# Expert stage: the hidden block ahead of the next weight copies, and ring places refilled piece by piece

### What does this kernel compute?

```python
def expert_block(xs):
    tok, g, e = xs
    xb = x_pad[tok]
    hb = jax.nn.silu(xb @ w_exp_gate[e]) * (xb @ w_exp_up[e])
    return (hb @ w_exp_down[e]) * g[:, None]
...
routed = jax.ops.segment_sum(yb.reshape(n_rows, D), row_tok, num_segments=T + 1)[:T]
shared = (jax.nn.silu(xf @ w_sh_gate) * (xf @ w_sh_up)) @ w_sh_down
return (shared + routed).reshape(B, S, D)
```

### What does the change do?

In each step VectorE multiplies the hidden block first and copies the next block's gate-up weights after it; ScalarE copies the down weights ahead of the block's output. The sync engine asks for A and B of the expert four further on as soon as A and B have been copied for the last time, ahead of telling of the next expert's halves, and for C once C has been copied. In the front stage the two scratch places are swapped, and the requests for experts 2 and 3 are split: each piece is asked for once what lay in it has been used.

```diff
-        h = raw[:, 3, 0:2, :].rearrange("p a n -> p (a n)").rearrange("p (t d) -> p t d", t=NT)
+        h = raw[:, 2, 0:2, :].rearrange("p a n -> p (a n)").rearrange("p (t d) -> p t d", t=NT)
...
-        sw = raw[:, 2]
+        sw = raw[:, 3]
...
-            sp.wait_ge(s_sp, 4)
-            sp.wait_ge(s_dn, 8)
-            fetch_expert(sp, io, r, 2, 2)
             sp.wait_ge(s_hst, 16 * NT)
             sp.wait_ge(s_turn, 2 * NT)
+            fetch_half(sp, io, r, 2, 2, 0)
+            fetch_half(sp, io, r, 2, 2, 1)
             sp.wait_ge(s_rt, NT)
             sp.wait_ge(s_cr, 1)
-            fetch_expert(sp, io, r, 3, 3)
+            fetch_down(sp, io, r, 2, 2)
+            sp.wait_ge(s_sp, 4)
+            fetch_half(sp, io, r, 3, 3, 0)
+            fetch_half(sp, io, r, 3, 3, 1)
+            sp.wait_ge(s_dn, 8)
+            fetch_down(sp, io, r, 3, 3)
...
+def fetch_half(sp, io, r, e, place, half):
+    for j, key in enumerate(("w_exp_gate", "w_exp_up")):
+        src = io[key][0].rearrange("e (h p k) f -> e h p (k f)", h=2, p=P)
+        sp.dma_start(r["raw"][:, place, half, 1024 * j:1024 * j + 1024],
+                     src[bass.ds(e, 1), half].rearrange("a p n -> p (a n)")).then_inc(r["s_raw"][half][place], 16)
+def fetch_down(sp, io, r, e, place):
     src = io["w_exp_down"][0].rearrange("e (k p) n -> e p k n", p=P)
     sp.dma_start(r["raw"][:, place, 2, :].rearrange("p (k n) -> p k n", k=2),
                  src[bass.ds(e, 1)].rearrange("a p k n -> p (a k) n")).then_inc(r["s_raw"][2][place], 16)
...
             relay(C, u, i)
+            if not last:
+                e = SLOTS * i + u
+                blocks = sp.value_load(r["ends"][0:1, bass.ds(e, 1)], min_val=1, max_val=BLOCKS)
+                for kind in (A, B):
+                    sp.wait_ge(s_cp[kind], blocks)
+                    fetch_half(sp, io, r, e + SLOTS, u, kind)
             if not (last and u == SLOTS - 1):
                 for kind in (A, B):
                     relay(kind, (u + 1) % SLOTS, i + (u + 1) // SLOTS)
             if not last:
-                blocks = sp.value_load(r["ends"][0:1, bass.ds(SLOTS * i + u, 1)], min_val=1, max_val=BLOCKS)
-                for kind in (A, B, C):
-                    sp.wait_ge(s_cp[kind], blocks)
-                fetch_expert(sp, io, r, SLOTS * i + u + SLOTS, u)
+                sp.wait_ge(s_cp[C], blocks)
+                fetch_down(sp, io, r, e + SLOTS, u)
...
             rows_copied(b + 1, u + 1)
+            down_weights(b, u, first)
             if not start:
                 copy_y(b, u, first, i)
-            down_weights(b, u, first)
...
-            gate_up_weights(b + 1, u + 1, first)
             dve.wait_ge(s_sg, b + 1)
             if not start:
                 dve.wait_ge(s_ht, b)
             nc.vector.tensor_tensor(h[:], g.ps[:, 2 + u % 2, P:F], sg[:], ALU.mult).then_inc(s_h, 1)
+            gate_up_weights(b + 1, u + 1, first)
```

More of the change, by code:

```diff
@@ L1413, in ffn_front_stage @@
         lists_f = m8.rearrange("p t a b -> p (t a b)")[:, 0:NB]
-        h = raw[:, 3, 0:2, :].rearrange("p a n -> p (a n)").rearrange("p (t d) -> p t d", t=NT)
-        w = raw[:, 3, 2, 0:KD * E].rearrange("p (k n) -> p k n", k=KD)
-        tmp = raw[:, 3, 2, KD * E:KD * E + NT * TOPK * E].rearrange("p (a e) -> p a e", e=E)
-        A = raw[:, 3, 2, KD * E:KD * E + (NT + 1) * E].rearrange("p (t e) -> p t e", e=E)
-        sw = raw[:, 2]
+        h = raw[:, 2, 0:2, :].rearrange("p a n -> p (a n)").rearrange("p (t d) -> p t d", t=NT)
+        w = raw[:, 2, 2, 0:KD * E].rearrange("p (k n) -> p k n", k=KD)
+        tmp = raw[:, 2, 2, KD * E:KD * E + NT * TOPK * E].rearrange("p (a e) -> p a e", e=E)
+        A = raw[:, 2, 2, KD * E:KD * E + (NT + 1) * E].rearrange("p (t e) -> p t e", e=E)
+        sw = raw[:, 3]
         blocks = xg.rearrange("p u d -> p (u d)")[:, 0:2 * TOPK * NB].rearrange("p (i k b) -> p i k b", i=2, k=TOPK)
@@ L1467, in _ @@
                              io[key][0].rearrange("(k p) n -> p k n", p=P)).then_inc(s_sw[i], 16)
-            fetch_expert(sp, io, r, 0, 0)
+            fetch_half(sp, io, r, 0, 0, 0)
+            fetch_half(sp, io, r, 0, 0, 1)
+            fetch_down(sp, io, r, 0, 0)
             for t in range(NT):
@@ L1471, in _ @@
                 sp.dma_start(r["h"][t * P:t * P + P, :], h[:, t, :]).then_inc(s_hst, 16)
-            fetch_expert(sp, io, r, 1, 1)
-            sp.wait_ge(s_sp, 4)
-            sp.wait_ge(s_dn, 8)
-            fetch_expert(sp, io, r, 2, 2)
+            fetch_half(sp, io, r, 1, 1, 0)
+            fetch_half(sp, io, r, 1, 1, 1)
+            fetch_down(sp, io, r, 1, 1)
             sp.wait_ge(s_hst, 16 * NT)
             sp.wait_ge(s_turn, 2 * NT)
+            fetch_half(sp, io, r, 2, 2, 0)
+            fetch_half(sp, io, r, 2, 2, 1)
             sp.wait_ge(s_rt, NT)
             sp.wait_ge(s_cr, 1)
-            fetch_expert(sp, io, r, 3, 3)
+            fetch_down(sp, io, r, 2, 2)
[4 more added lines that the diff above has]
+            fetch_down(sp, io, r, 3, 3)
         @block.gpsimd
```

### What did one profiled run look like?

One profiled execution on the slowest core, in us unless ns is written; L12 is line 12 of the kernel. 1 busy time (PEld: TensorE's weight loads), 2 busy tenths in 40 slices (PEclk: granted clock), 3 DMA queues, 4 the chain that ended last, 5 costly groups with the idle time before them and its releaser, 6 DMA issues. The chain is left out here.

```text
span 2063.7 us, 29262 instructions
## 1 busy us (share of the span) xinstructions
PE 1814.0 (88%) x9192; PEld 1226.4 (59%) x9192; DVE 935.8 (45%) x1480; ACT 772.1 (37%) x1290; POOL 473.7 (23%) x424
## 2 busy tenths in 40 slices
PE   7988998998788888989888865999899869999999
PEld 3864665676354444544444423676475558888887
DVE  4673664446733333333333326564556753323332
ACT  3222544422143544445344423453645532222221
POOL 0896991000022322323222302110011100000000
PEclk9999999999988998999999977998889989999999
DMA  8755552125189799899999762332110013231321
GB/s 296 188 166 162 154 143 62 60 86 212 71 303 374 282 374 381 314 376 354 402 400 382 279 258 75 88 82 58 41 36 21 11 52 113 91 122 62 102 88 75
DMA packets 171003, 371.36 MB, mean 180 GB/s; under 512 B 35741, under 2 KB 73068, under 8 KB 170672
## 3 DMA queue, kind: packets, MB, share of 16 engines
q1 hardware_dynamic: 151616, 326.45, 44.2%
q0 software_dynamic: 19312, 43.92, 6.7%
HBM read 353.90 MB, written 29.23 MB: 186 GB/s over the span
## 5 line engine op out<-in xcount | busy, mean ns | idle before, releaser
L2009 DVE COPY work_places<-exp_raw 128x2048 f32 x156 | 189.9, 1243 | 382.9 <-SPq L1846 261.5
L1923 PE MATMUL ps<-work_places,xgT 128*64 128x256 f32 x2464 | 329.9, 427 | 11.2 <-issue 8.8
L1923 PEld LDWEIGHTS ps<-work_places,xgT 128*64 128x64 f32 x2464 | 208.7, 154 | 109.6 <-issue 38.1
L1893 POOL DMA_INDIRECT y_rows<-exp_y,out_index x77 | 96.6, 1255 | 414.6 <-ACT exp_y L1984 403.3
L105 PE MATMUL ps<-h4T,w_up_parts 128*128 128x512 f32 x768 | 177.2, 393 | 5.4 <-DVE w_up_parts L111 5.4
L105 PE MATMUL ps<-w_down_parts,hidden_parts 128*128 128x512 f32 x768 | 174.4, 389 | 0.0
L105 PE MATMUL ps<-mix_hT,w_parts 128*128 128x512 f32 (+1 forms) x576 | 159.8, 432 | 9.8 <-DVE normed L3004 5.0
L105 PEld LDWEIGHTS ps<-h4T,w_up_parts 128*128 128x128 f32 x768 | 146.1, 190 | 36.3 <-ACT w_up_parts L165 5.7
L105 PEld LDWEIGHTS ps<-w_down_parts,hidden_parts 128*128 128x128 f32 x768 | 144.1, 188 | 29.9
L1976 ACT COPY work_places<-exp_raw 128x2048 f32 x77 | 146.4, 1901 | 25.4 <-issue 25.4
L1938 PE MATMUL ps<-work_places,exp_hT 128*64 128x512 f32 x616 | 150.8, 610 | 3.1 <-ACT exp_hT L1999 3.1
(11 more groups left out here) (441 smaller groups left out, 2954.1 us busy)
## 6 DMA issues: line engine op xcount, KB each, us to landing
exp_raw<-in_w_exp_gate SPq DMA_DIRECT2D x128, 512.0 KB, 6.4
exp_raw<-in_w_exp_up SPq DMA_DIRECT2D x128, 512.0 KB, 7.4
exp_raw<-in_w_exp_down SPq DMA_DIRECT2D x64, 1024.0 KB, 10.9
w_up_raw<-in_w_up SPq DMA_DIRECT2D x15, 1024.0 KB, 5.2
w_down_raw<-in_w_down SPq DMA_DIRECT2D x15, 1024.0 KB, 5.1
exp_raw<-y_rows SPq DMA_DIRECT2D x12, 1024.0 KB, 16.4
xg<-in_w_in SPq DMA_DIRECT2D x42, 256.0 KB, 3.4
gate_cols<-in_w_mod POOLq DMA_DIRECT2D x18, 512.0 KB, 4.6
```

The costliest lines, as they stand in the source:

```text
L1893: pool.indirect_dma_start(y_halves, bass.IndirectOffsetOnAxis(ap=oidx[:, u:u + 1], axis=0), y[:, u % 2, :], None, bounds_check=2 * TOPK * ...
L1923: mm = nc.tensor.matmul(g.ps[ROWS * n:ROWS * n + ROWS, 2 + u % 2, 0:F], xT[:, u % 2, k, ROWS * half:ROWS * half + ROWS], w[:, :, k, P * n: ...
L2009: nc.vector.tensor_copy(work[:, place(kind, u), :], piece_at(kind, e)).then_inc(s_cp[kind], 1)
```

### How fast was the old version?

| what | before |
|---|---|
| time, median of 3 runs | 2060.18 us (2058.96 to 2061.35) |
| profiled execution: time, span | 2065.52 us, 2063.7 us |
| PE, DVE, ACT busy over the span | 88%, 45%, 37% |
| first to last gate-up weight copy starts | 570.0 to 1189.8 us |
| DMA share 520 to 560 us, 560 to 600 us | 0.04, 0.79 |
| 600 to 750 us, three stretches of 50 us | 0.88, 0.85, 0.87 |
| 750 to 800 us | 1.01 |
| 800 to 900 us, two stretches | 0.88, 0.87 |
| 900 to 1150 us, five stretches | 0.98, 0.97, 1.02, 1.02, 0.93 |
| 1150 to 1200 us | 0.51 |

### Faster or slower?

New time over old: 0.9685, so faster.

The changed kernel takes 1997.21 us (median of 4 runs, 1990.73 to 1998.38) against 2060.76 us before (4 runs): a ratio of 0.9685, with a 95% interval of 0.9661 to 0.9708. That is 63.5 us faster, twice the 32 us forecast and outside the range of 2010 to 2046 us.

The account below looks back on a forecast made before the run. With the hidden-block wait gone, weight transfers were to bound the expert stage; 30 us from earlier refills and about 2 us from early requests gave 2060 - 32 = 2028 us, between 2010 and 2046 us.

Parts of the forecast that it names:

- TensorE's largest wait is for the hidden block, late because of the sync engine's standing in the wait for down copies: Expert blocks: 69.2 us of TensorE waits, expected nearly all to go; sync engine stood 372.2 us waiting for down-weight copies.
- Refilling two thirds of a place one block earlier wins most of the idle DMA time, 30 us: Expert stage: asking about one block earlier wins 30 us of idle DMA; repeats of an expert with full ring keep the rest.
- 46 us of idle DMA is all that can be won, and 32 us with the early requests is what comes: From 560 to 1180 us: about 571 us of transfers leave about 46 us of DMA idleness; total gain 32 us.
- The early requests for experts 2 and 3 are worth 2 us, as the ring is full then: Front stage: 6.3 MB, 15.6 us at 402 GB/s, moves partly into 520 to 560 us; gain about 2 us.
- The weights then become the limit: Expert blocks, once the hidden block needs no copy: weight transfers limit; DMA share 1.02 at the full 402 GB/s.
- A deeper queue of requests delays the gathers and makes the kernel slower: Row gathers and scatters: about 0.1 us for each of 77 blocks more than is won; 2068 us, chance of slower 0.05.

### Why was the prediction wrong in size and in cause?

**The main cause, as measured.** In the kernel before, one loop ran through four engines: the end of ScalarE's down copy released the sync engine; it issued five weight requests before it told VectorE of weights that had already landed (its own waits for landings come to 7.6 us in all); VectorE's copies ended too late for the hidden block, which stood behind them; TensorE waited, 2.6 us on average, and ran its next products at a lower clock; and ScalarE's next down copy stood behind the copy of the output, which waits for one of TensorE's products (103.8 us in 76 waits). The hidden block was late in 27 of the 77 steps, never in two in a row: in the step after a late one the slow products gave the copies time (done at 812.68 us, the activation only at 812.94). Two single reorderings each open the loop. With the down copy moved ahead of the output copy, and nothing else, the kernel took 1997.59 us, the time of the whole change (1997.21 us). With the hidden block moved ahead of the weight copies, and nothing else, it took 2007.94 us. All of the gain is thus to be had from swapping two operations on ScalarE.

**"TensorE's largest wait is for the hidden block, late because of the sync engine's standing in the wait for down copies": right.** The wait of 69.2 us is gone, and the way back through the down copy is shown by the kernel in which only the down copy moved (1997.59 us). What the prediction did not draw from it is that the down copy's own place is then a lever; the diff's two moved lines on ScalarE got no term.

**"Refilling two thirds of a place one block earlier wins most of the idle DMA time, 30 us": the step that failed.** With the refill put back and the other parts kept, the kernel took 1998.95 us, so the refill is not needed. Added alone to the kernel before it cost 1.1% (2080.07 us): one request and then four stand between the down copy and the next weight copies, 3.78 us in place of 3.19, and TensorE's waits grew from 69.2 to 82.6 us. DMA had not been idle for want of early requests; what fits all the runs is that it was idle because the loop held up the copies that empty the places.

**"46 us of idle DMA is all that can be won, and 32 us with the early requests is what comes": the size.** The shares gave nearly the right store of idleness, but not its limit on the gain. (The 571 us of transfers take in all of 1150 to 1200 us and leave 49 of the 620 us, not 46; the trace gives 49 too.) Of 49 us of idle DMA between the first copy and the last landing, 38 went, not 30; with ScalarE's order alone the share of that stretch is 0.99 of 558.5 us, so that about 43 went. A further 16 us of transfers moved ahead of it with the early requests, which leave DMA idle at the start of the stage. Two stretches had no term: from the last landing to the combination's first product 6.5 us less, and 5.8 us less in the rest, whose code is the same. No hidden block was late in the first of them; some 3 of its 6.5 us come from the last block, whose turned hidden block TensorE awaited 1.6 us in place of 3.1 and whose down product took 1.94 us in place of 3.55, and the others from where in a step the last weights landed. The rest of the kernel took 839.5 to 845.4 us over the eight profiled executions, so this last part isn't put down to the change.

**"The early requests for experts 2 and 3 are worth 2 us, as the ring is full then": nearly right.** With them put back the time was 2001.77 us, and the stage 5.9 us longer in the trace; the intervals of the two kernels overlap.

**"The weights then become the limit": borne out by the shares, but not as a wait for weights on their way.** Six of the seven changed kernels, with quite different orders, end with a DMA share of 0.99 to 1.01 over the 500 us from 600 us on, and stages of 587 to 597 us; the seventh is the one in which the loop stayed. The changed kernel moves 399 GB/s over these 500 us, against 361 before, and the highest stretches of 50 us have 409 GB/s. The Trainium skill's "Perfetto Trace Analysis", section Roofline, says that a core that works alone is bounded by its 16 DMA engines, at about 435 GB/s; no stretch of 50 us here goes above that. Yet in the changed kernel the sync engine waited for landings only 11.2 us in 4 waits, and VectorE waited 56.0 us in 24 waits for the sync engine to tell it of weights. TensorE's remaining 44.0 us of waits are thus mostly a late telling again (36.8 us, in 19 of 33 waits), now behind requests that themselves take longer to issue. These rows of the changed kernel show one such wait (start us, us, engine, line, operation [idle before <-releaser]):

```profile
775.47 1.65 SPq L1741 DMA_DIRECT2D exp_raw<-in_w_exp_gate  x1
...
779.93 1.03 SPq L1741 DMA_DIRECT2D exp_raw<-in_w_exp_up  x1
...
781.45 2.37 DVE L2025 COPY work_places<-exp_raw 128x2048 f32 x2 [3.70 <-SPq L1857]
...
782.82 3.67 PE L1939 MATMUL ps<-work_places,xgT 128*64 128x256 f32 x32 [2.90 <-DVE work_places L2025]
```

The four requests take 5.5 us from the first start to the last end (775.47 to 780.96); at 808.62 to 810.50 us four took 1.9. No run with fewer bytes, or with another engine asking for them, was made, so how much of the 44.0 us either would save is open.

**"A deeper queue of requests delays the gathers and makes the kernel slower": did not happen.** The weight requests did take longer to land, 11.1 to 14.9 us in place of 6.4 to 10.9 by the medians, but the gathers of rows took 6.3 us against 6.1; for the scatters the trace gives no such median after the change.

**The clock was left out.** Stretches of the kernel before around a late hidden block (length, busy us by engine, PEclk, DMA share, GB/s) show it:

```profile
804.20:806.40 2.20, 0.00 (x0) 0.00 (x0) 2.20 (x5) 1.83 (x2) 0.70 (x1) 1.00 1.02 408
807.14:809.80 2.66, 2.66 (x17) 2.24 (x19) 0.00 (x0) 0.08 (x1) 1.02 (x1) 0.66 1.03 402
809.80:812.60 2.80, 2.80 (x20) 2.02 (x16) 2.28 (x2) 0.00 (x0) 0.00 (x0) 0.71 1.01 400
815.36:819.03 3.67, 3.67 (x34) 2.27 (x33) 0.00 (x0) 2.58 (x3) 1.97 (x2) 1.00 1.02 406
```

After TensorE has stood idle for 2.3 us the granted clock is 0.66 and 0.71 on average, and a block's 32 gate-up products take 5.48 us; at a clock of 1.00 they take 3.67. So such a wait cost about 4.2 us, not 2.3. Over the stage the busy time of the 2464 gate-up products fell by 23.3 us, from 329.9 to 306.6; with the 25.2 us between the waits of 69.2 us before and 44.0 us after, that is most of the 60.4 us by which the stage is shorter. The Trainium skill's "TensorE: Matmul & The Clock Gate", section What's actually happening, has two levels only, 1.2 GHz when idle and 2.4 GHz when busy; the trace agrees in that a stretch after a longer wait (2.93 us, in the kernel with only the sync engine's order changed) was granted 0.50, and averages between 0.5 and 1 then mix the two:

```profile
810.60:813.90 3.30, 3.30 (x16) 3.28 (x18) 0.16 (x1) 0.09 (x1) 1.02 (x1) 0.50 1.03 407
```

### What carries over to other kernels?

When several engines wait for each other in turn, follow one cycle round by its start and end times until it closes, and price every operation that stands on it, on each engine: here two operations swapped on ScalarE gave the whole gain. The sign of it stood in ScalarE's own list, 103.8 us in 76 waits of at most 1.4 us for TensorE's down product, on an engine that was busy for only 37% of the span. An engine that both asks for new data and tells of data that has come makes every request a delay of the telling, so a finer refill can cost time even if it asks earlier. A DMA share of 0.93 was no transfer limit here; the better sign of one was that orders which differ all ended at 1.0. Even then the list of waits tells which engine the limit works through.

### What did the runs show of the hardware that was not expected?

A request itself can hold the sync engine up. The longest issue of a weight request was 4.24 us in the changed kernel and 0.76 us before, with medians of 0.34 to 0.39 and 0.34 to 0.44 us; 80 of the 320 requests took more than 0.9 us, and none before. All 320 kept the sync engine for 218 us, against 131 before. Two of the rows for these issues (instances, duration in ns min/median/max, first and last start us), after and then before:

```profile
L1741 SPq DMA_DIRECT2D exp_raw<-in_w_exp_up x128: 376/391/4242, 497.0 to 1104.5; - x128
```

```profile
L1737 SPq DMA_DIRECT2D exp_raw<-in_w_exp_down x64: 383/438/760, 494.9 to 1168.8; - x64
```

Full transfers alone do not explain it: from 1000 to 1100 us the kernel before had a share of 1.02 and no issue above 0.76 us. What differed was that requests took longer to land after the change (11.1 to 14.9 us in place of 6.4 to 10.9 by the medians); that too many of them are under way at once is a guess that no run tests.
